# Four input-tile transposes moved to the DMA queue, the first attention bias moved ahead, two gate chains exchanged

**Profiler page.** One profiled execution on the slowest core, in us unless ns is written; L12 is line 12 of the kernel. 1 busy time (PEld: TensorE's weight loads), 2 busy tenths in 40 slices (PEclk: granted clock), 3 DMA queues, 4 the chain that ended last, 5 costly groups with the idle time before them and its releaser, 6 DMA issues.

```text
span 2028.5 us, 30002 instructions; the slowest of 8 cores (2021.5 to 2028.5 us)
## 1 busy us (share of the span) xinstructions
PE 1994.4 (98%) x11728; PEld 1019.3 (50%) x11728; DVE 825.3 (41%) x1019; ACT 488.2 (24%) x760; POOL 120.2 (6%) x228
## 2 busy tenths in 40 slices
PE   6999999999999999999999999999999999999997
PEld 4885455466566444444444444444444444444443
DVE  4526555644343322221124444444444444444427
ACT  4512567634444411111101300000000000000013
POOL 2000133310000000000000000000000000000000
PEclk9999999999999999999999999999999999999999
DMA  8854333422421383434464814444444433334424
GB/s 231 225 100 89 71 63 63 84 61 59 95 61 34 67 205 71 86 62 94 83 145 84 154 38 78 83 84 83 83 84 83 68 67 69 68 67 78 84 42 166
DMA packets 43563, 183.36 MB, mean 90 GB/s; under 512 B 28321, under 2 KB 28321, under 8 KB 29857
## 3 DMA queue, kind: packets, MB, share of 16 engines
q0 software_dynamic: 11664, 144.71, 38.3%
q1 hardware_dynamic: 31762, 36.73, 6.0%
HBM read 303.06 MB, written 8.39 MB: 154 GB/s over the span
## 4 chain that ended last, share of the span: by engine, by line
PE 97%; DMA 1%; DVE 1%; ACT 1%; issue 0%; POOL 0%; ACTq 0%; DVEq 0%; POOLq 0%; SPq 0%
PE ps L342 53%; PE ps L955 19%; PE ps L633 8%; PE ps L568 5%; PE ps L787 4%; PE ps L979 2%; PE ps L830 1%; PE ps L808 1%; DMA xt_c<-xw 1%; PE ps L985 0%; PE ps L689 0%; PE ps L553 0%; DVE xn_a L1270 0%; ACT junk L1001 0%; DMA ybT<-ybt_d 0%
## 5 line engine op out<-in xcount | busy, mean ns | idle before, releaser
L1461 DVE TENSOR_TENSOR hres<-hres,ps 128x2048 f32<-128x2048 f32 x119 | 272.2, 2287 | 243.8 <-PE ps L955 225.4
L342 PE MATMUL ps<-uT_own,wslot_a 128*128 128x512 bf16 x1536 | 347.8, 381 | 1.4 <-DVE uT_own L1497 1.4
L342 PEld LDWEIGHTS ps<-uT_own,wslot_a 128*128 128x128 bf16 x1536 | 150.0, 98 | 181.4 <-issue 5.1
L342 PE MATMUL ps<-uT_own,wslot_d 128*128 128x512 bf16 x1024 | 230.3, 379 | 0.0
L955 PE MATMUL ps<-wslot_c,hid_a 128*128 128x512 bf16 x896 | 202.5, 379 | 0.0
L955 PE MATMUL ps<-wslot_b,hid_b 128*128 128x512 bf16 x896 | 202.5, 379 | 0.0
L342 PEld LDWEIGHTS ps<-uT_own,wslot_d 128*128 128x128 bf16 x1024 | 100.2, 98 | 120.8
L955 PEld LDWEIGHTS ps<-wslot_b,hid_b 128*128 128x128 bf16 x896 | 87.6, 98 | 105.8
L955 PEld LDWEIGHTS ps<-wslot_c,hid_a 128*128 128x128 bf16 x896 | 87.6, 98 | 105.8
L1207 ACT ACTIVATE rr_a<-ps 128x512 f32<-128x512 f32 x64 | 38.2, 597 | 378.6 <-PE ps L342 378.6
L342 PE MATMUL ps<-uT_own,wslot_b 128*128 128x512 bf16 x576 | 128.7, 379 | 0.0
(11 more groups left out here) (329 smaller groups left out, 2274.9 us busy)
## 6 DMA issues: line engine op xcount, KB each, us to landing
wslot_a<-w_up POOLq DMA_DIRECT2D x8, 2048.0 KB, 23.8
wslot_c<-w_down POOLq DMA_DIRECT2D x8, 2048.0 KB, 16.5
wslot_d<-w_up POOLq DMA_DIRECT2D x8, 2048.0 KB, 23.7
wslot_b<-w_down POOLq DMA_DIRECT2D x8, 2048.0 KB, 16.8
wslot_a<-w_gate POOLq DMA_DIRECT2D x6, 1536.0 KB, 11.2
hres<-xw SPq DMA_DIRECT2D x8, 1024.0 KB, 22.6
wslot_b<-w_gate POOLq DMA_DIRECT2D x5, 1536.0 KB, 11.0
wslot_c<-w_gate POOLq DMA_DIRECT2D x5, 1536.0 KB, 10.8
```

The source lines that it names most:

```text
L342: ins = e.matmul(out, lhsT=lhs[i], rhs=rhs[i], start=i == 0, stop=i == len(lhs) - 1)
L1461: e.tensor_tensor(out=hres[:, t, :], in0=hres[:, t, :], in1=y, op=ALU.add).then_inc(y_d, 1)
```

**Starting point.**

| What | Value |
| --- | --- |
| median of 3 runs | 2027.15 us (2027.01 to 2027.6) |
| the profiled execution: time, span of its slowest core | 2030.09 us, 2028.5 us |
| PE, DVE, ACT, POOL busy | 98%, 41%, 24%, 6% of the span |
| share of the chain of waits that PE holds | 97% |
| granted TensorE clock, all cores | 0.995 to 0.998 |
| DMA engines' busy share, 40 to 50 us and 50 to 60 us | 0.99 and 0.58 |
| ybT transposes by DMA, issue to landing, least, median, most | 2.3, 2.3, 11.7 us |
| last part of the value weights issued | 36.71 us |

**Reference program.**

```python
def mixer_block(u, ...):
    z = u @ w_in                       # HGRN2 q/f/i/gate, attention q/k/v, two branch gates
    o = hgrn2_scan(q, 1 - g, i, log_g) # chunks of 64, 8 heads
    y_a = rms_norm(o, hg_norm_w) * silu(hg)
    y_b = chunk_band_attention(aq, ak, av, rel_bias)   # 16 heads, own chunk and 8 before
    merged = sigmoid(ga) * (y_a @ w_branch_a) + sigmoid(gb) * (y_b @ w_branch_b)
    return merged @ w_out

h = x + mixer_block(rms_norm(x, norm_mix_w), ...)
h = h + square(relu(rms_norm(h, norm_mlp_w) @ w_up)) @ w_down
return rms_norm(h, norm_final_w)
```

**Patch.** Tiles 4 to 7 are transposed by DMA as tiles 8 to 15 are, issued on SP ahead of its loads of tiles 8 to 11. The first bias subtraction and the first biased scores stand on DVE ahead of the last HGRN2 output scaling (`dve_om(e, 15)`). In the gates, the third half's third part comes before the second half's fourth. Lists and counts of semaphores follow.

```diff
@@ -240,7 +240,7 @@
             return 4 * i + part + 1
         if part < 2:
             return 2 * i + part + 1
-        return {(1, 2): 7, (0, 2): 8, (0, 3): 9, (1, 3): 10, (2, 2): 11, (2, 3): 12}[i, part]
+        return {(1, 2): 7, (0, 2): 8, (0, 3): 9, (2, 2): 10, (1, 3): 11, (2, 3): 12}[i, part]
 
 
 
@@ -248,7 +248,7 @@
                [(i, 2) for i in range(6)] + [(i, q) for i in (6, 7) for q in (0, 1, 2)] + [(i, 3) for i in range(8)] +
                [(i, q) for i in range(8, 16) for q in range(4)])
 
-    T_AT = (0, 0, 2, 3, 6, 9, 15, 18)
+    T_AT = (0, 0, 2, 3)
 
 
     ROW_AT = (-1, -1, 0, 0, 3, 5, 12, 14, 19, 21, 24, 26, 29, 32, 36, 40)
@@ -326,11 +326,11 @@
             return uT, slice(t0 + (i % 4) * 128, t0 + (i % 4) * 128 + 128)
 
         def wait_transposed(e, i):
-            if i < 8:
+            if i < 4:
                 e.wait_ge(n_ea, i + 1)
                 e.wait_ge(n_ed, i + 1)
             else:
-                e.wait_ge(n_t[i % 2], 16 * (i // 2 - 3))
+                e.wait_ge(n_t[i % 2], 16 * (i // 2 - 1))
 
         def wait_value_drained(e, n):
 
@@ -352,7 +352,10 @@
             for dst, src in ((lbl, lbl_d), (hgw, hgw_d), (crep, crep_d), (hb, hb_d)):
                 e.dma_start(out=dst, in_=src).then_inc(c_dma, 16)
 
-
+            for i in range(4, 8):
+                uT, ts = tile_cols(i)
+                e.wait_ge(n_xn, i + 1)
+                e.dma_start_transpose(out=uT[:, :, ts], in_=xn[i % 2]).then_inc(n_t[i % 2], 16)
             e.wait_ge(v_in[3], 16)
             for i in range(8, 12):
                 e.wait_ge(n_xn, i - 3)
@@ -429,7 +432,7 @@
             elif u < U_GT:
                 e.wait_ge(t_c, (12, 25, 32, 44, 57, 64)[u - U_AT])
             elif u < U_OUT:
-                e.wait_ge(g_p, 8 * (u - U_GT + 1) if u > U_GT else 10)
+                e.wait_ge(g_p, 8 * (u - U_GT + 1) if u > U_GT else 11)
             elif u < U_MLP:
 
                 e.wait_ge(o_p, {34: 4, 35: 28, 36: 24, 37: 20, 38: 32}[u])
@@ -483,7 +486,7 @@
                 if i in (5, 7):
                     values_quarter(i // 2)
             for s in n_t:
-                e.wait_ge(s, 64)
+                e.wait_ge(s, 96)
             weight_loads(e, 2)
             for u in range(3, 7):
                 wait_unit_used(e, u - 3)
@@ -576,7 +579,7 @@
                 e.matmul(bk[c], lhsT=ones_f[0:1, :], rhs=wrow[0:1, c * 512:(c + 1) * 512], start=True, stop=True).then_inc(wm_p, 1)
             e.wait_ge(c_pool, 6)
             for n in range(64):
-                for i in range(8):
+                for i in range(4):
                     if T_AT[i] == n:
                         pe_transpose(e, i)
                 if n == 0:
@@ -589,7 +592,7 @@
             if m >= 2:
                 e.wait_ge(ha_kt, m - 1)
             elif m == 1:
-                e.wait_ge(n_ea, 8)
+                e.wait_ge(n_ea, 4)
             else:
                 wait_value_drained(e, 63)
             bt = bk[3 + 3 * (m % 2)].bitcast(BF16)
@@ -868,13 +871,12 @@
             chain(e, bk[b], [sl[:, k0 + k, :] for k in range(n)], [src[:, k, ts] for k in range(n)], g_p)
 
         def pe_gates(e):
-            for i in range(32):
-                for part in range(3 if i == 1 else 2 if i < 3 else 0, 4):
-                    if i < 2 and part == 3:
-
-                        for k in range(4):
-                            e.wait_ge(y_t[k], 112 if i == 0 and k > 1 else 128)
-                    pe_gate(e, i, part)
+            for i, part in [(0, 2), (0, 3), (2, 2), (1, 3), (2, 3)] + [(i, part) for i in range(3, 32) for part in range(4)]:
+                if i < 2 and part == 3:
+
+                    for k in range(4):
+                        e.wait_ge(y_t[k], 112 if i == 0 and k > 1 else 128)
+                pe_gate(e, i, part)
 
         def out_group(i):
 
@@ -1263,16 +1265,16 @@
                         e.wait_ge(n_sd, i + 1)
                         e.reciprocal(rstd0[:, i:i + 1], sd0[:, i:i + 1]).then_inc(n_rstd, 1)
                         e.wait_ge(n_rstd, i + 1)
-                        if 2 <= i < 10:
+                        if 2 <= i < 6:
                             e.wait_ge(n_tp, 2 * (i - 1))
-                        elif i >= 10:
-                            e.wait_ge(n_t[i % 2], 16 * (i // 2 - 4))
+                        elif i >= 6:
+                            e.wait_ge(n_t[i % 2], 16 * (i // 2 - 2))
                         e.scalar_tensor_tensor(out=xn[i % 2], in0=xts[i % 4], scalar=rstd0[:, i:i + 1], in1=wmix, op0=ALU.mult,
                                                op1=ALU.mult).then_inc(n_xn, 1)
 
             rows(-1)
             for n in range(64):
-                for i in range(8):
+                for i in range(4):
                     if T_AT[i] == n:
                         uT, ts = tile_cols(i)
                         e.wait_ge(n_tp, 2 * i + 2)
@@ -1385,6 +1387,10 @@
                     dve_om(e, n - 1)
             dve_at_drain(e, 3)
             dve_at_drain(e, 5)
+
+            dve_bias(e, 0)
+            e.wait_ge(td_b, 2)
+            dve_scores(e, 0)
             dve_om(e, 15)
 
         def dve_at_drain(e, g):
@@ -1422,12 +1428,12 @@
                                    op1=ALU.mult).then_inc(td_y, 1)
 
         def dve_attn(e):
-            dve_bias(e, 0)
             for P in range(64):
                 j, qt = P // 8, P % 8
-                if qt == 0:
-                    e.wait_ge(td_b, 2 * (j + 1))
-                dve_scores(e, P)
+                if P:
+                    if qt == 0:
+                        e.wait_ge(td_b, 2 * (j + 1))
+                    dve_scores(e, P)
                 if P:
                     dve_weighted(e, P - 1)
                 if P == 1:
```

**Predicted.** PE was taken to bound the kernel, at 97% of the span. The sum 2027.2 - 7.4 + 12 + 2 + 5 = 2038.8 us became 2038 us with some waits overlapping; 8 times in 10 between 2025 and 2047.

**Outcome.** Run time went up by 0.69%.

| What | Before | After |
| --- | --- | --- |
| median of 5 runs | 2027.15 us | 2040.96 us |
| ratio of after to before, 95% interval | | 1.0069 (1.0057 to 1.0081) |
| profiled execution: time, span of its slowest core | 2030.09, 2028.5 us | 2040.96, 2039.4 us |
| start to history (first stage), median of 8 cores | 146.4 us | 163.9 us |
| of it, from the first product of the ninth tile (tile 8) on | 55.9 us | 60.3 us |

The stage rows are differences between the starts of PE's rows in the timelines of all cores, medians over the cores. The kernel is slower by 13.8 us in its medians and by 13.5 us in the median span of its cores: the first stage loses 17.4 us, attention gains 3.8, the gates 0.5.

A forecast was written before the change was run, and what follows sets the result against it.

The forecast's parts named there:

- The hole at the fifth tile: First stage: the fifth tile's DMA transpose, beside the w_v load, lands near 59 us, leaving PE a 12 us hole.
- The hole of 2 us for the sixth tile: First stage: the sixth tile follows about 5.5 us behind the fifth for only 3.5 us of work, costing 2 us more.
- The loads of tiles 8 to 11 behind the transposes on one queue: First stage: these loads queue behind the eighth tile's transpose, the ninth's transpose behind them, costing some 5 us more.
- The gain on PE: First stage: four of eight tile transposes leave PE, 0.89 us each, 3.6 us gained in all.
- Attention: Start of attention: with bias and scores ahead of the last output scaling, 2.3 of 2.9 us of PE waits go.
- The gates: Gates: one gate chain put ahead covers PE's 1.5 us wait for the last ybT, gaining 1.5 us.
- The other way that the forecast named: First stage: transpose lands after about 6 us, holes shrink to 3 to 5 us, kernel about 2023 us; faster 0.15.

**Why the prediction was right.**

The forecast was slower, 2038 us; measured 2040.96 us. The main cause is the transpose of the fifth tile by DMA, issued at 40.8 us while the pool's loads of tiles 6 and 7 and of the last quarter of the value weights were in flight. It landed 18.6 us later, right after those loads had run out, and PE stood for 14.4 to 16.8 us. Holding these loads back until that transpose had landed took PE's hole to 2.7 to 4.6 us and the kernel from 1.0069 to 1.0006 of the time before. With the four transposes back on PE, and the edits to attention and gates kept, it took 0.9977; so these loads are about two thirds of what the moved transposes cost.

Point by point:

- The hole at the fifth tile. Forecast: landing near 59 us, 12 us of hole. Landing was at 59.4 us, though the transpose was issued at 40.8 us and not at the 43.3 of the forecast, and the mechanism was the one named. The hole was larger, about 15 us as the median of the cores, because PE had done its products ahead of it by 43.7 us (median), not 47. The 47 was read from the slowest core of before, where the fifth tile's turn came 2.6 us later than on the median core (43.57 against 41.0 us), and it kept the wait of 0.8 us for the normed tile in front of those products.
- The clock was left out of the sum. In the hole the granted clock fell to 0.50 (1.2 GHz), and the 64 matmuls behind it took 9.98 us; at a clock of 1.00 the same 64 took 7.15 us (on two cores of the kernel with the loads held back). That is 2.8 us; over the cores the median of that row is 9.3 us, so 2.2 us. The length of the hole does not decide it here: with the loads held back, holes of 3.0 to 4.6 us were still followed by 8.6 to 9.9 us on five cores.
- The hole of 2 us for the sixth tile did not appear: its transpose landed 5.8 us after its issue at 55.4 us, at 61.2 us, while PE was busy with the fifth tile's products from 59.8 us on.
- The loads of tiles 8 to 11 behind the transposes on one queue. Forecast: 5 us. Measured: 4.4 us more from the ninth tile's first product to the end of the stage. With these loads moved up among the last two of the four transposes that stretch took 56.1 us instead of 60.3, although the first hole stayed. The wait shows up under another name: PE waits for a PSUM drain on VectorE, which stands in VectorE's list behind the norm of a tile whose load or buffer is late.
- The gain on PE, 3.6 us for the transposes of four tiles, stands, and with it went a wait for the normed fifth tile that the sum had left out (median of the cores 0.9 us).
- Attention gave 3.8 us, forecast 2.3. The waits that vanished, 1.6 and 1.3 us less a new one of 0.7, are 2.2 us, as forecast. The rest is the clock, which the sum left out: on the two cores of before whose clock stayed at 1.00 over the 20 us around these waits, the stage lost just these 2.2 us against after; on five cores at 0.91 it lost 3.6 to 3.9 us, and on one at 0.83 5.1 us. After, it is 1.00 on all.
- The gates gave 0.5 us, forecast 1.5. The 1.5 us wait was that of the profiled core alone; the other seven cores of the same execution waited 0 to 0.4 us there. With the transposes undone and the attention and gates edits kept, the kernel took 2025.04 against 2029.42 us, so these gains are real (ratio 0.9977).

The sum of medians for the first stage: hole 15.05 + clock 2.2 + late loads 4.4 - transposes 3.6 - wait 0.9 = 17.1 us; measured 17.4. With 3.8 and 0.5 us gained behind it, these terms explain 12.8 of the 13.5 us that the median span of the cores grew; where the rest goes is not shown.

The direction and the main cause were foreseen; that the time came within 3 us is partly luck. The sum had 6.2 us too little (hole 3, its clock 2.2, gates 1) and 5.0 us too much (sixth tile 2, late loads 0.6, attention 1.5, the wait 0.9), and these nearly cancel. The other way that the forecast named, holes of 3 to 5 us and 2023 us, was priced too low: with the loads held back the hole was that small, but the kernel still took 1.0006 of the time before, because the late loads and part of the clock loss stayed.

**What to carry to other kernels.**

A transpose moved from TensorE to DMA is free only where it lands before TensorE needs it. Its many small packets lose against large loads in flight, so look at what is queued at the moment of its issue, not at the landing time of the same transpose elsewhere (6.1 us there, 18.6 us here). Look, too, at what stands behind it on the issuing queue, because later loads move with it. And where PE waits for a microsecond or two, read the granted clock behind the wait on every core as well as the wait: here the same waits cost clock on six cores of eight.

**What the runs showed of the hardware.**

- With large loads on one queue and a transpose on another, the transpose moved 195 packets against 196 of the loads in 5 us, but 0.05 MB against 1.42 MB; with the loads gone the same queue moved 2160 packets in 2 us.
- The issue of the starved transpose held SP's queue for 14.4 us, against 1.7 to 5.5 us for the other transposes of that stage shown above, and the sixth tile, normed by 44.0 us, had its transpose issued only at 55.4 us.
- With two waits of 1.6 and 1.3 us and a short burst of work between them, the same on all 8 cores, the mean granted clock over 20 us was 1.00 on two cores, 0.91 on five and 0.83 on one; without them it was 1.00 on all.
- With the pool's loads held back, holes of 2.9 and 3.2 us at the fifth tile left the 64 matmuls behind them at 7.15 us; on five other cores, with holes of 3.0 to 4.6 us, the clock fell (to a mean of 0.50 to 0.74 over 4 us) and they took 8.6 to 9.9 us.
